# A hybrid encoder trunk with a product-key expert mixer: the first route by one head and then in parts, attention constants waited for later, the latents' norms spread out, and 44 rows of tile 0 added on VectorE

## The chip, the core and the metric

The kernel runs on one core of a Trainium2 chip. A core has five engines, each with its own queue: TensorE (PE, matrix products and transposes), VectorE (DVE), ScalarE (ACT), GpSimd (POOL, which here also issues the gathers) and SyncE (SP, which issues the other transfers), and 16 DMA engines that move what these ask for. Engines meet only at semaphores. The metric is the device time of one launch in microseconds; less is better.

## What is computed

Two layers over 512 tokens of width 1024, all in float32. `x` is normalised and projected to 1952 columns for four groups of four heads: A (banded, with a sink), B (dense, normalised q and k, 2-D rotary), C (dilated) and D (latent attention). Then comes an expert mixer with 16384 experts:

```python
for l in range(DEPTH):
    h = rms_norm(x, g_mix[l]); z = h @ w_in[l]
    # o_a .. o_d: four kinds of attention on the columns of z
    y = concat of rms_norm(o_a) .. rms_norm(o_d)
    x = x + y @ w_out[l]
    x = x + peer_ffn(rms_norm(x, g_ffn[l]), w_q[l], sub_keys[l], u_tab[l], v_tab[l])
return rms_norm(x, g_final)

def peer_ffn(h, ...):                      # per token, 8 heads
    s1, i1 = top_k(scores of half 1, 16); s2, i2 = top_k(scores of half 2, 16)   # of 128 keys each
    best, sel = top_k(all 256 sums, 16);  eidx = i1 * 128 + i2 at sel;  gate = softmax(best)
    a = gelu(u_tab[eidx] . h);  out = sum over 8 x 16 experts of gate * a * v_tab[eidx]
```

## The kernel before

Tokens lie on the 128 partitions, so there are four tiles of 128 tokens. In each layer one program runs through these stages.

**Projections.** For each of four blocks of `w_in` (488 columns) and each tile, PE makes `z` (line 494); the sixteen results are copied out by ACT (even numbers) and DVE (odd numbers). PSUM banks go round in threes, so PE can't begin result 2 before result 1 has been copied. DVE's copies stand behind `dve.wait_ge(ld_attn, ...)` (line 1058), a wait for eight transfers of constants that SP issues after two blocks of `w_in`. Between DVE's last four copies stand `b_squares`, `b_norm`, `b_swapped` and `b_rotary` for group B.

**Attention.** 64 units (16 heads by four tiles). Per unit PE makes scores (line 569), transposes the probabilities (577) and multiplies with the values (590); DVE takes the maxima (`maxima`, 1152) and half the copies, ACT the exponentials and the other half. A dictionary `between` gives DVE extra steps at certain units: for the latents of group D the squares (line 1071), sums (1074, 1075), and at unit 8 the norm of all four tiles (`c_norm`, 1079 and 1081). PE needs them at unit 13.

**From attention to the gathers.** PE makes the output projection in eight halves (line 628) and, for tile 0, queries in blocks of four lists (`first_queries`, 646), turns them (655) and makes scores (636). A list is one half of one head's keys, so two lists are a head. `find_steps` (five steps) takes the best 16 of each list on DVE and `pick_steps` (thirteen steps) the best 16 sums of each head; the last step writes the rows' indices and lets POOL gather. These eighteen steps together are called a route here.

**Gathers.** Each tile has 128 slots (8 heads x 16 experts). What the program calls a row `n` is one slot of one tile: an indirect DMA (line 453) that brings, for each of 128 tokens, the 2048 values of one expert's `u` and `v`, 1.05 MB. The ring has six buffers in tile 0 (four in `WB`, `SPARE`, and `QK`) and eight later. For every row DVE makes the product of `u` with `h` (line 1440), ACT the gelu, weight and a diagonal matrix with it (951, 955, 961), and PE adds the weighted `v` into PSUM (749). Where `on_dve(n)` holds, DVE adds the row to `x` instead (1359), three products later (`DVE_LAG`); before, that is 24 rows, every third of 42 to 113.

**The order** of everything is written by hand. PE and ACT run `after_row(t, s)` and DVE `before_row(t, s)` at row `s` of tile `t`; these place the rest of the output projection, the queries of tiles 1 to 3 (four parts each at rows 43 to 106, line 665), routes and gates between the rows. `gates` turns a route's best sums into weights after ACT's `exponents`. Before, tile 0 is routed by two heads ahead of row 0 and six heads in rows 3 to 20, one step on every row; tile 1 by four heads in rows 78 to 95, one step on every row, and four from row 111 on at every second row; tiles 2 and 3 at every fourth row.

## Time and profile before

| | us |
|---|---|
| three timed runs | 3415.51, 3418.18 (median), 3420.77 |
| the profiled execution, its own time | 3420.65 |
| its span, first to last instruction | 3418.9 |
| PE busy, share of the span | 2837.4, 83% |
| DVE busy | 2006.3, 59% |
| ACT busy | 1227.0, 36% |
| POOL busy | 1160.6, 34% |
| gathers, share of the 16 DMA engines' span | 76.5% (1073.81 MB of 1145.99) |

The profile page gives such sums, the span in forty slices, and the chain of work that ended last. Of that chain 46% is DMA, 31% PE and 13% DVE. A trace of the same execution can be asked for any stretch: what an engine did in order of time, how long it stood idle before an instruction and what released it (in square brackets), and busy time by stretch. An engine's busy share is a mean over stages with different limits, so stages are looked at one by one. The clock given is the mean that TensorE was granted, 1.00 being 2.4 GHz and 0.50 being 1.2 GHz.

### The profile page before, as it was taken

How to read it: one execution, taken by the hardware profiler on the slowest of the kernel's cores; microseconds unless marked ns; L12 is line 12 of the kernel's file. 1: busy time of each engine (PE TensorE's matmuls, PEld its weight loads, DVE VectorE, ACT ScalarE, POOL GpSimd, SP SyncE). 2: the span in 40 equal slices, each digit the busy share in tenths (PEclk: the TensorE clock that was granted, in tenths of full speed). 3: DMA queues.
4: the chain of work that ended last, by engine and by line, in shares of the span. 5: the costliest groups of instructions: out<-in, count | busy, mean ns of one | idle time of the engine just before them, and what ended most of it. 6: DMA issues, size and time to landing. Idle time of an engine off the chain costs nothing.

```text
span 3418.9 us, 28015 instructions
## 1 busy us (share of the span) xinstructions
PE 2837.4 (83%) x7720; PEld 1270.8 (37%) x7720; DVE 2006.3 (59%) x4495; ACT 1227.0 (36%) x3714; POOL 1160.6 (34%) x1047
## 2 busy tenths in 40 slices
PE   7899898878777877787788998988787787777777
PEld 3476444423322332222245764444232233222222
DVE  1454855877755775554404648567777557755444
ACT  1254342333333333433312533423333333334333
POOL 1100243444444443333311003434445334443332
PEclk9999999999999999999998999999999999999999
DMA  4210799899999999999932117999999999999997
GB/s 174 80 50 13 268 396 406 344 408 421 421 421 421 408 422 421 421 421 421 395 112 81 50 38 284 401 387 377 410 421 421 421 421 412 421 422 422 421 421 330
DMA packets 166281, 1145.99 MB, mean 335 GB/s; under 512 B 21360, under 2 KB 21872, under 8 KB 33520
## 3 DMA queue, kind: packets, MB, share of 16 engines
q0 software_dynamic: 147456, 1073.81, 76.5%
q1 hardware_dynamic: 18672, 70.40, 5.4%
q8 instruction: 65, 1.06, 0.1%
q14 instruction: 88, 0.72, 0.1%
HBM read 1142.03 MB, written 2.10 MB: 335 GB/s over the span
## 4 chain that ended last, share of the span: by engine, by line
DMA 46%; PE 31%; DVE 13%; ACT 4%; issue 2%; POOL 1%; DVEq 1%; SPq 1%; ACTq 0%
DMA WB<-in_peer_uv_dram,SH 16%; DMA SH<-in_peer_uv_dram,SH 13%; PE BK L749 11%; DMA HT<-in_peer_uv_dram,SH 9%; DMA QK<-in_peer_uv_dram,SH 7%; PE BK L494 5%; PE BK L590 3%; DVE WB L1440 3%; PE BK L569 3%; PE BK L628 2%; PE BK L646 2%; ACT SH L961 2%; DVE SH L1440 1%; PE BK L577 1%; ACT SH L955 1%
## 5 line engine op out<-in xcount | busy, mean ns | idle before, releaser
L749 PE MATMUL BK<-WB,SH 128*128 128x512 f32 x2032 | 1018.8, 632 | 293.0 <-ACT SH L961 290.1
L453 POOL DMA_INDIRECT WB<-in_peer_uv_dram,SH x556 | 608.0, 1094 | 1400.7 <-PE BK L749 719.5
L1440 DVE CUSTOM_DVE_ANT_0 WB<-WB,H 128x1024 f32<-128x1024 f32 x556 | 676.6, 1223 | 429.8 <-DMA WB<-in_peer_uv_dram,SH 429.5
L951 ACT ACTIVATE SH<-SH 128x1 f32<-128x1 f32 x1024 | 207.5, 203 | 1572.1 <-DVE SH L1440 1571.4
L749 PEld LDWEIGHTS BK<-WB,SH 128*128 128x128 f32 x2032 | 370.3, 196 | 913.8 <-ACT SH L961 599.6
L749 PE MATMUL BK<-HT,SH 128*128 128x512 f32 x768 | 379.3, 618 | 82.4 <-ACT SH L961 79.6
L961 ACT ACTIVATE SH<-ID,SH 128x128 f32<-128x128 f32 x976 | 391.7, 401 | 32.8
L1440 DVE CUSTOM_DVE_ANT_0 HT<-HT,H 128x1024 f32<-128x1024 f32 x192 | 235.2, 1225 | 219.4 <-DMA HT<-in_peer_uv_dram,SH 219.4
L749 PE MATMUL BK<-SH 128*128 128x512 f32 x552 | 274.7, 621 | 74.8 <-ACT SH L961 74.4
L955 ACT ACTIVATE SH<-SH 128x1 f32<-128x1 f32 x1024 | 301.5, 294 | 34.9
L749 PE MATMUL BK<-QK,SH 128*128 128x512 f32 x552 | 270.7, 613 | 46.6 <-ACT SH L961 46.1
L453 POOL DMA_INDIRECT HT<-in_peer_uv_dram,SH x192 | 209.1, 1089 | 255.7 <-PE BK L749 244.5
L1440 DVE CUSTOM_DVE_ANT_0 SH<-SH,H 128x1024 f32<-128x1024 f32 x138 | 168.9, 1224 | 146.0 <-DMA SH<-in_peer_uv_dram,SH 146.0
L749 PEld LDWEIGHTS BK<-HT,SH 128*128 128x128 f32 x768 | 132.8, 190 | 324.2 <-ACT SH L961 213.8
L1440 DVE CUSTOM_DVE_ANT_0 QK<-QK,H 128x1024 f32<-128x1024 f32 x138 | 168.9, 1224 | 139.8 <-DMA QK<-in_peer_uv_dram,SH 139.5
L494 PE MATMUL BK<-WB,HT 128*128 128x488 f32 x512 | 214.9, 581 | 19.0 <-DVE SH L981 19.0
L453 POOL DMA_INDIRECT SH<-in_peer_uv_dram,SH x138 | 149.0, 1079 | 159.9 <-PE BK L749 152.0
L453 POOL DMA_INDIRECT QK<-in_peer_uv_dram,SH x138 | 145.9, 1057 | 161.3 <-PE BK L749 141.9
L749 PEld LDWEIGHTS BK<-SH 128*128 128x128 f32 x552 | 98.2, 192 | 239.3 <-ACT SH L961 153.6
L665 PE MATMUL BK<-HT,WB 128*128 128x384 f32 x512 | 184.0, 496 | 0.0
L749 PEld LDWEIGHTS BK<-QK,SH 128*128 128x128 f32 x552 | 98.3, 191 | 201.3 <-ACT SH L961 117.6
L981 DVE COPY SH<-BK 128x512 f32<-128x512 f32 (+3 forms) x92 | 59.3, 646 | 173.2 <-PE BK L494 159.5
(149 smaller groups left out, 2477.5 us busy)
## 6 DMA issues: line engine op xcount, KB each, us to landing
WB<-in_w_q_dram SPq DMA_DIRECT2D x56, 512.0 KB, 7.8
WB<-in_w_in_dram SPq DMA_DIRECT2D x8, 1952.0 KB, 9.5
WB<-in_peer_uv_dram,SH POOLq DMA_INDIRECT x556, 14.5
QRY<-in_w_out_dram SPq DMA_DIRECT2D x2, 4096.0 KB, 12.8
QRY<-in_masks_dram SPq DMA_DIRECT2D x4, 1024.0 KB, 16.8
HT<-in_peer_uv_dram,SH POOLq DMA_INDIRECT x192, 15.3
SH<-in_peer_uv_dram,SH POOLq DMA_INDIRECT x138, 15.3
QK<-in_peer_uv_dram,SH POOLq DMA_INDIRECT x138, 15.1
```

The source lines that it names most:

```text
L453: nc.gpsimd.indirect_dma_start(out=RING[RING_AT[n]], out_offset=None, in_=table, in_offset=bass.IndirectOffsetOnAxis(ap=IDX[t % 2][:, s:s ...
L494: ins = nc.tensor.matmul(b[:, 0:ZC], HT[:, k, t * P:(t + 1) * P], WZ[c][:, k, :], start=(k == 0), stop=(k == KD - 1))
L569: nc.tensor.matmul(BK[:, t, ks], QT[0:w, i % 2, t * P:(t + 1) * P], keys[:, ks], start=True, stop=True).then_inc(s_full, 1)
L590: ins = nc.tensor.matmul(OUT[:, t, :], PT[:, u % 3, kt * P:(kt + 1) * P], v, start=(kt == key_tiles(u)[0]), stop=(kt == key_tiles(u)[-1]))
L628: ins = nc.tensor.matmul(b, HT[:, k, t * P:(t + 1) * P], WO[:, k, n * 512:(n + 1) * 512], start=(k == 0), stop=(k == KD - 1))
L646: ins = nc.tensor.matmul(b.rearrange("p (a n) -> p a n", a=QB), HT[:, k, 0:P], WQ4[(i + WQ_FROM // 4) % (WQ_SLOTS // 4)][:, :, k, :], star ...
L665: ins = nc.tensor.matmul(b[:, 0:SEQ - P], WQ[WQ_FROM + i % QB][:, k, :], HT[:, k, P:SEQ], start=(k == 0), stop=(k == KD - 1))
L749: ins = nc.tensor.matmul(YV[t % 2][:, b, :], DIAG[:, PE_ROWS[n] % NDIAG, :], RING[RING_AT[n]][:, D + b * 512:D + (b + 1) * 512], start=(s ...
L951: nc.scalar.activation(AGELU[:, s:s + 1], ADOT[:, s:s + 1], ACT.Gelu).then_inc(gelu_done, 1)
L955: nc.scalar.activation(WGT[:, s:s + 1], AGELU[:, s:s + 1], ACT.Copy, scale=GATE[t % 2][:, s:s + 1]).then_inc(w_done, 1)
L961: nc.scalar.activation(DIAG[:, PE_ROWS[n] % NDIAG, :], ID[:], ACT.Copy, scale=WGT[:, s:s + 1]).then_inc(diag_ready, 1)
L1440: v.tensor_tensor_reduce(out=u, in0=u, in1=H[:, t, :], scale=1.0, scalar=0.0, op0=ALU.mult, op1=ALU.add, accum_out=ADOT[:, s:s + 1])\
```

## The change

Five things are changed; what is computed stays.

1. DVE's waits for constants move from ahead of the projections' copies to ahead of `b_norm`. `b_swapped` joins `b_norm` after copy 11 and `b_rotary` goes after copy 13, so nothing follows the last copy.
2. The latents' sums go to units 2 and 4, variances to 5, ACT's root to 6, the inverse to 8 and the norms of the four tiles to units 9, 10, 11 and 12.
3. Tile 0's first queries come in five blocks (2, 2, 4, 4, 4 lists), and its routes are heads 0, 1, 2 to 3 and 4 to 7; tile 1's are 0 to 3 and 4 to 7. The ring begins with `SPARE` and `QK`; gathers 2 to 5 wait for the query blocks whose weights lie in their buffers.
4. Routes: heads 2 to 3 on every row from 6 to 23; heads 4 to 7 on every second row from 24 to 58; tile 1's halves on every second row from 82 to 116 and, in tile 1, from 2 to 36; tiles 2 and 3 on every third row from 46.
5. DVE adds rows 0 to 3 and, from 28 to 127, those with `n % 5` of 0 or 2: 44 rows of tile 0 instead of 24. PE's accumulation starts and stops at its own first and last row.

```diff
+FIRST_LISTS = [(0, 2), (2, QB), (QB, 2 * QB), (2 * QB, 3 * QB), (3 * QB, HC)]
+PARTS = [(0, 0, 1), (0, 1, 2), (0, 2, HALF), (0, HALF, PH), (1, 0, HALF), (1, HALF, PH), (2, 0, PH), (3, 0, PH)]
...
-    order, place, before, last = list(range(R_FIRST)), [], [], {}
+    order, place, before, last = [4, 5, 0, 1, 2, 3], [], [], {}
...
-    return 42 <= n < 114 and n % 3 == 0
+    return n < 4 or 28 <= n < SLOTS and n % 5 in (0, 2)
...
                     if ROW_BEFORE[n] is not None:
                         worked_off(pool, l, ROW_BEFORE[n])
+                    elif n == 2:
+                        full(pool, l, ("q0", 2))
+                    elif n == 4:
+                        full(pool, l, ("q0", 3))
...
-                        if s == QRY_AT + 2 * HC + 1:
-                            next_scores(1, 3, 0, HC // 2)
+                            next_scores(1, 4, 0, HC // 2)
...
-                    elif t + 1 < NT and s == 20:
-                        next_scores(t + 1, t + 4, 0, HC)
+                    elif t + 1 < NT and s == 40:
+                        next_scores(t + 1, t + 5, 0, HC)
...
-                    if u == 4:
+                    if u == 6:
                         root(l, ROOT_C, 8, LATENTS)
...
+                def b_swapped_and_norm():
+                    dve.wait_ge(ld_const, 16 * 6)
+                    dve.wait_ge(ld_attn, (l + 1) * 16 * 8)
+                    v.tensor_scalar(NSK[:], SK[:], -1.0, None, ALU.mult)
+                    b_norm()
+                    dve.drain()
+                    b_swapped()
...
-                    if i > 2 * NT:
+                    if 2 * NT < i < 3 * NT + 2:
                         dve.drain()
-                        (b_squares, b_norm, b_swapped, b_rotary)[(i - 2 * NT) // 2]()
+                        (b_squares, b_swapped_and_norm, b_rotary)[(i - 2 * NT) // 2]()
...
-                between = {0: c_squares, 1: c_sums, 2: lambda: variances([(4, 256), (4, 128)], LATENTS),
-                           6: lambda: inverse(l, ROOT_C, 8, LATENTS), 8: c_norm,
+                between = {0: c_squares, 2: c_sums_q, 4: c_sums_kv,
+                           5: lambda: variances([(4, 256), (4, 128)], LATENTS),
+                           8: lambda: inverse(l, ROOT_C, 8, LATENTS),
+                           9: lambda: c_norm((0,)), 10: lambda: c_norm((1,)),
+                           11: lambda: c_norm((2,)), 12: lambda: c_norm((3,)),
...
-                        elif s == 77:
-                            scores_here(3)
...
-                        if 3 <= s < 3 + len(rest):
-                            run(rest[s - 3:s - 2])
-                        if 78 <= s < 78 + len(halves[0]):
-                            run(halves[0][s - 78:s - 77])
-                        if s >= 111 and s % 2:
-                            run(halves[1][(s - 111) // 2:(s - 111) // 2 + 1])
+                        elif s == 81:
+                            scores_here(5)
...
+                        if 6 <= s < 6 + len(route[2]):
+                            run(route[2][s - 6:s - 5])
+                        elif 24 <= s and s % 2 == 0:
+                            run(route[3][(s - 24) // 2:(s - 22) // 2])
+                        if 82 <= s and s % 2 == 0:
+                            run(route[4][(s - 82) // 2:(s - 80) // 2])
...
                 scores_here(0)
-                for step in early:
-                    step()
-                    dve.drain()
+                run(route[0])
+                residual(2)
+                scores_here(1)
+                run(route[1])
+                residual(3)
```

Line numbers of the changed kernel are higher than those of the kernel before (on DVE the copies are L1005 instead of L981, B's rotary steps L1077 and L1079 instead of L1053 and L1055).

DVE, the end of the projections of layer 0, before: from B's inverse root to the first copy of keys (`L981 COPY QK`).

```order
L993 RECIPROCAL RST<-RST 128x24
L1038 TENSOR_TENSOR SH<-SH,RST 128x4x384
L1042 TENSOR_TENSOR SH<-SH,GQK 128x4x256
L1042 TENSOR_TENSOR SH<-SH,GQK 128x4x128
L981 COPY SH<-BK 128x488
L1049 TENSOR_TENSOR SH<-SH,ROPE 128x24x16 x4
L981 COPY SH<-BK 128x488
L1053 TENSOR_TENSOR SH<-SH,ROPE 128x4x384
L1055 TENSOR_TENSOR SH<-SH 128x4x384
L981 COPY QK<-BK 64x512
```

And after the change, the same place, from the copy ahead of the constants:

```order
L1005 COPY SH<-BK 128x488
L1084 TENSOR_SCALAR NSK<-SK 128x4
L1017 RECIPROCAL RST<-RST 128x24
L1062 TENSOR_TENSOR SH<-SH,RST 128x4x384
L1066 TENSOR_TENSOR SH<-SH,GQK 128x4x256
L1066 TENSOR_TENSOR SH<-SH,GQK 128x4x128
L1073 TENSOR_TENSOR SH<-SH,ROPE 128x24x16 x4
L1005 COPY SH<-BK 128x488
L1077 TENSOR_TENSOR SH<-SH,ROPE 128x4x384
L1079 TENSOR_TENSOR SH<-SH 128x4x384
L1005 COPY SH<-BK 128x488
L1005 COPY QK<-BK 64x512
```

The two rotary steps over 4x384 elements, which stood between the last copy of a projection and the copy of the keys, now stand ahead of that last copy, and the step on `SK`, which needs the constants, stands behind the sixth copy.

PE, from the last part of output half 2 to the scores of tile 0, before. L646 are query blocks, L655 their transposes, L636 scores, L628 the output projection.

```order
L628 MATMUL BK<-QRY,HT 128x512 x3
L646 MATMUL BK<-WB,HT 128x512 x8
L628 MATMUL BK<-QRY,HT 128x512 x2
L655 MATMUL BK<-ID,H 128x128 x4
L628 MATMUL BK<-QRY,HT 128x512 x2
L636 MATMUL BK<-SH 128x128 x4
L646 MATMUL BK<-WB,HT 128x512 x16
L655 MATMUL BK<-ID,H 128x128 x4
L636 MATMUL BK<-SH 128x128 x4
L646 MATMUL BK<-WB,HT 128x512 x8
L655 MATMUL BK<-ID,H 128x128 x4
```

After the change (L655 queries, L664 transposes, L643 scores, L635 output projection):

```order
L635 MATMUL BK<-QRY,HT 128x512 x3
L655 MATMUL BK<-WB,HT 128x256 x8
L635 MATMUL BK<-QRY,HT 128x512 x2
L664 MATMUL BK<-ID,H 128x128 x2
L635 MATMUL BK<-QRY,HT 128x512 x2
L643 MATMUL BK<-SH 128x128 x2
L655 MATMUL BK<-WB,HT 128x256 x8
L635 MATMUL BK<-QRY,HT 128x512 x2
L664 MATMUL BK<-ID,H 128x128 x2
L635 MATMUL BK<-QRY,HT 128x512 x2
L643 MATMUL BK<-SH 128x128 x2
```

The first scores now follow a block of two lists (128x256) and two transposes; a second small block follows, and the rest of output half 3 moved ahead of the large blocks.

POOL, the first gathers of layer 0, before:

```order
L453 DMA WB<-in_peer_uv_dram,SH 128x2048 [waits idx_ready]
L453 DMA WB<-in_peer_uv_dram,SH 128x2048 x3
L453 DMA SH<-in_peer_uv_dram,SH 128x2048
L453 DMA QK<-in_peer_uv_dram,SH 128x2048
L453 DMA WB<-in_peer_uv_dram,SH 128x2048 [waits row_used] x4
L453 DMA SH<-in_peer_uv_dram,SH 128x2048 [waits row_used]
L453 DMA QK<-in_peer_uv_dram,SH 128x2048 [waits row_used]
```

And after:

```order
L460 DMA SH<-in_peer_uv_dram,SH 128x2048 [waits idx_ready]
L460 DMA QK<-in_peer_uv_dram,SH 128x2048
L460 DMA WB<-in_peer_uv_dram,SH 128x2048 [waits psum_full]
L460 DMA WB<-in_peer_uv_dram,SH 128x2048
L460 DMA WB<-in_peer_uv_dram,SH 128x2048 [waits psum_full]
L460 DMA WB<-in_peer_uv_dram,SH 128x2048
L460 DMA SH<-in_peer_uv_dram,SH 128x2048 [waits row_added]
L460 DMA QK<-in_peer_uv_dram,SH 128x2048 [waits row_added]
L460 DMA WB<-in_peer_uv_dram,SH 128x2048 [waits row_added] x2
```

The first two gathers go to `SPARE` (in `SH`) and `QK`, the next four wait for two query blocks (`psum_full`), and gathers 6 to 9 wait for rows added by DVE (`row_added`) where they waited for PE (`row_used`).

DVE, four rows of tile 0 beside tile 1's first route, before (L1440 products, L1359 an added row, L1240 to L1257 steps of the route):

```order
L1440 ISA SH 128x1
L1240 MAX SH<-BK 128x8 x8
L1359 SCALAR_TENSOR_TENSOR X<-WB,SH,X 128x1024
L1440 ISA WB,SH<-WB,H 128x1024
L1440 ISA SH 128x1
L1244 MAX_INDEX SH<-SH,BK 128x8 x8
L1440 ISA WB,SH<-WB,H 128x1024
L1440 ISA SH 128x1
L1248 MATCH_REPLACE SH<-SH,BK 128x128 x8
L1440 ISA WB,SH<-WB,H 128x1024
L1440 ISA SH 128x1
L1253 MAX SH<-SH 128x8 x8
```

A step of the route stands on every one of these rows; with the change it stands on every second.

## Rows read from the trace of the kernel before

**Rows 1.** The page: GB/s moved in each of the forty slices.

```profile
GB/s 174 80 50 13 268 396 406 344 408 421 421 421 421 408 422 421 421 421 421 395 112 81 50 38 284 401 387 377 410 421 421 421 421 412 421 422 422 421 421 330
```

**Rows 2.** Stretches: window, length, busy us (instructions) by engine, clock, DMA share, GB/s.

```profile
363.70:435.70 72.00, 63.84 (x172) 29.38 (x171) 65.48 (x208) 26.57 (x74) 27.13 (x24) 1.00 0.89 330
435.70:500.30 64.60, 57.77 (x141) 25.08 (x140) 35.70 (x63) 33.47 (x91) 26.76 (x24) 0.98 1.00 401
500.30:589.70 89.40, 81.66 (x214) 40.84 (x214) 50.65 (x72) 26.87 (x90) 35.29 (x32) 0.97 1.00 403
589.70:651.10 61.40, 49.70 (x130) 24.69 (x129) 52.17 (x146) 14.93 (x51) 22.17 (x16) 0.92 0.86 336
651.10:737.40 86.30, 67.09 (x169) 30.74 (x168) 59.55 (x145) 28.57 (x90) 37.89 (x32) 0.94 0.98 392
737.40:1700.00 962.60, 768.63 (x1600) 281.62 (x1599) 584.18 (x1238) 359.65 (x1172) 405.95 (x384) 0.98 1.01 420
2348.60:2429.60 81.00, 64.71 (x169) 29.41 (x168) 59.56 (x145) 28.79 (x90) 39.39 (x32) 1.00 0.98 392
```

**Rows 3.** Start of both layers: chain (start, us, what), then PE's timeline [idle before <-releaser].

```profile
27.39 11.73 DMA QRY<-in_w_ukv_dram
...
40.00 20.37 PE BK L494 x44
...
40.00 94.03 PE BK L494 x224
...
40.00 35.51 PE L494 MATMUL BK<-WB,HT 128*128 128x488 f32 x81 [11.42 <-DVE SH L981]
...
1740.21 30.00 PE L494 MATMUL BK<-WB,HT 128*128 128x488 f32 x68 [7.55 <-DVE SH L981]
```

**Rows 4.** Timelines of DVE, POOL and PE behind the last projection of layer 0.

```profile
134.81 1.76 DVE L1053 TENSOR_TENSOR SH<-SH,ROPE 128x1536 f32<-128x1536 f32 x1
136.65 3.19 DVE L1055 TENSOR_TENSOR SH<-SH 128x1536 f32<-128x1536 f32 x1
...
147.11 3.17 DVE L1071 TENSOR_TENSOR HT<-SH 128x1536 f32<-128x1536 f32 x1
...
145.22 3.44 POOL L444 TENSOR_TENSOR SH<-SH 128x1536 f32<-128x1536 f32 x1
...
140.76 3.75 PE L569 MATMUL BK<-QK 128*128 128x256 f32 x6 [5.87 <-DVE QK L981]
```

**Rows 5.** Stretches among the first attention units, columns as in rows 2.

```profile
134.70:181.10 46.40, 32.06 (x152) 24.64 (x151) 30.61 (x82) 19.22 (x49) 13.51 (x4) 0.78 0.38 148
168.05:171.93 3.88, 0.08 (x2) 0.04 (x1) 3.48 (x13) 0.70 (x4) 0.00 (x0) 0.82 0.00 0
171.93:177.50 5.57, 5.57 (x19) 4.14 (x20) 1.74 (x6) 1.31 (x4) 0.00 (x0) 0.51 0.00 0
```

**Rows 6.** Timelines of PE, DVE and POOL at the first route of layer 0.

```profile
336.08 7.03 PE L646 MATMUL BK<-WB,HT 128*128 128x512 f32 x16
...
347.91 0.15 DVE L976 COPY TICK<-LOFF 128x1 f32<-128x1 f32 x1 [15.46 <-PE BK L636]
...
363.76 1.13 POOL L453 DMA_INDIRECT WB<-in_peer_uv_dram,SH  x1 [215.10 <-DVE SH L1312]
...
381.51 1.70 POOL L453 DMA_INDIRECT WB<-in_peer_uv_dram,SH  x1 [10.40 <-PE BK L749]
```

**Rows 7.** Products and added rows (ns min/median/max), POOL's waits (us, times), DVE around row 77.

```profile
L1440 DVE CUSTOM_DVE_ANT_0 WB<-WB,H x556: 1202/1225/1296, 371.3 to 3405.7; 128x1024 f32<-128x1024 f32 x186
...
L1359 DVE SCALAR_TENSOR_TENSOR X<-WB,SH,X x48: 1283/1284/1286, 498.8 to 2403.6; 128x1024 f32<-128x1024 f32 x48
...
  POOL WB L453: 225.6, 48
...
597.24 0.15 DVE L976 COPY TICK<-LOFF 128x1 f32<-128x1 f32 x1 [6.15 <-PE BK L636]
...
597.00:646.00 49.00, 39.66 (x94) 18.94 (x93) 46.00 (x139) 12.02 (x42) 20.72 (x15) 0.90 0.83 318
```

More of the change, by code:

```diff
@@ L1309, in rows_and_best @@
                         at = slice(h0 * TOPK, h1 * TOPK)
-                        if t == 0 and h0 == 0:
-                            full(dve, l, ("q0", NQ0 - 2))
                         v.tensor_scalar(IDX[t % 2][:, at], EIDX[:, at], LOFF[:, 0:1], None, ALU.add).then_inc(idx_ready, 1)
@@ L1347, in run @@
                         step()
-                early = find_steps(0, EARLY) + pick_steps(0, 0, EARLY)
-                rest = find_steps(2 * EARLY, PH) + pick_steps(0, EARLY, PH)
-                halves = [find_steps(0, HALF) + pick_steps(1, 0, HALF), find_steps(HALF, PH) + pick_steps(1, HALF, PH)]
-                later = {t: find_steps() + pick_steps(t) for t in range(2, NT)}
+                route = [find_steps(h0, h1) + pick_steps(t, h0, h1) for t, h0, h1 in PARTS]
                 def add_row(n):
@@ L1409, in before_row @@
                     else:
-                        if t == 1 and s < 20 and s % 2:
-                            run(halves[1][9 + s // 2:10 + s // 2])
-                        elif t == 1 and s == 23:
-                            gates(3, 1, HALF, PH)
+                        if t == 1 and s == 0:
+                            scores_here(6)
+                        elif t == 1 and s % 2 == 0:
+                            run(route[5][(s - 2) // 2:s // 2])
+                        if t == 1 and s == 41:
+                            gates(5)
+                        if s < DVE_LAG and on_dve(t * SLOTS + s - DVE_LAG):
+                            add_row(t * SLOTS + s - DVE_LAG)
                         if s == 8:
@@ L1416, in before_row @@
                         if t + 1 < NT:
-                            if s == 25:
-                                scores_here(t + 4)
-                            if s >= 26 and s % 4 == 2 and (s - 26) // 4 < len(later[t + 1]):
-                                run(later[t + 1][(s - 26) // 4:(s - 22) // 4])
-                            if s == 108:
-                                gates(t + 3, t + 1)
+                            if s == 45:
+                                scores_here(t + 6)
+                            if s >= 46 and s % 3 == 1:
+                                run(route[t + 5][(s - 46) // 3:(s - 43) // 3])
+                            if s == 104:
+                                gates(t + 5)
                         elif 15 <= s < 15 + t:
```

145 lines of the change are left out of this document (81 added, 64 removed).

## The prediction

> **What bounds the kernel now.** I read the page's forty slices first. In each of the two layers the moved bytes stand near 421 GB/s for most of the time, with two valleys down to 13 and 38 GB/s [rows 1]. So a layer is two jobs in a row. In attention the DMA engines rest, and TensorE (PE) and VectorE (DVE) set the pace. Behind it 512 rows of 1.05 MB are gathered; GpSimd (POOL) issues each when the ring buffer of the sixth (from row 128 on, the eighth) row before it is free.
>
> The second view is a table of stretches, cut where POOL has issued round numbers of gathers [rows 2]. From gather 128 on, 384 gathers take 962.6 us, 2.51 us each, at 420 GB/s and a DMA share of 1.01: no other engine can hurry them. Ahead of it, in tile 0, the cost of one is 3.00 us (24 gathers), 2.69 (24), 2.79 (32), 3.84 (16) and 2.70 (32). DVE is busy 65.48 of 72.00 us in the first of these and 52.17 of 61.40 in the fourth, the two places where it takes a step of a route on every row; DMA is down to 330 and 336 GB/s there. So a layer's time is its attention, the start of the gathers, tile 0's two bunches, and then 2.5 us a row.
>
> The third view is the timeline of PE wherever it starts after an idle time, with the chain of waits. PE stands still 11.42 us in layer 0 and 7.55 us in layer 1 ahead of line 494, released by DVE; the chain shows that DVE waited for the last attention constant, landed at 27.39 + 11.73 = 39.1 us [rows 3]. It stands still 5.87 us more after the projections, for two rotary steps of group B [rows 4], and 3.88 us among the first units [rows 5].
>
> **The change part by part.**
>
> *Constants waited for later.* DVE's copies of the projections no longer stand behind its wait for the constants, so PE's 11.42 and 7.55 us go. Late next would be the second block of `w_in`. It is issued ahead of all constants in the same queue, and even the last of these had landed at 39.1, while PE comes to the block two projections of 94.03 / 14 = 6.7 us after 40.00 - 11.42 = 28.6, at 42. I take nothing for it. Behind the idle time 44 matmuls took 20.37 us (0.463 each) against 0.409 for the 180 after them (94.03 - 20.37 = 73.66 us), so 2.4 us of slow clock go as well; layer 1 is taken alike [rows 3]. Sum 13.8 + 9.9 = 23.7 us, bounds 19 and 25. The wait now stands ahead of B's norm, when the constants have long landed.
>
> *Group B's swap and rotary two copies earlier.* They ended at 139.9, 5.1 us after 134.81, with PE waiting [rows 4]. DVE copies one projection in 13.4 us of PE's work, so 5 us more between two copies are covered. 5.1 us a layer; without that cover they would come back.
>
> *Latents' norms spread over four units, their sums over two.* The norms were one block at unit 8. PE waits 3.88 us in it, and is busy all of the 5.57 us behind it at a mean clock of 0.51, the level of 1.2 GHz, where at 2.4 they would take 2.9 [rows 5]. With four pieces of 0.8 us I expect 3 us of the idle time and 2.7 us of slow clock to go. The squares keep their 3.17 us. ACT's root comes two units later with the same table load. Bounds: DVE was busy 30.61 of the 46.40 us from 134.7 to 181.1; without the 4.95 moved, and with some 5 us of gaps, the stretch can't shrink by more than 15 us, and the rotary's 5.1 and 1 of the rest are the least. I take 5.1 + 3 + 2.7, so 11 us a layer, 22 in all.
>
> One row at this place bears on a rule. DVE's squares, L1071, start at 147.11, POOL's L444 ends at 145.22 + 3.44 = 148.66, and L1071 ends 1.62 us behind that [rows 4]. The Trainium skill, "SBUF — State Buffer", Who interferes with whom, says that a VectorE instruction with two SBUF inputs and a GpSimd instruction that reads SBUF hold each other up, one of them for the whole instruction. By that rule the squares, now begun near 141, could wait out POOL's instruction before this one, and the sum would be some 2 us a layer smaller: 3328, inside the forecast's case.
>
> *First route by one head.* A first query block of four lists takes PE 7 us, the first scores are in DVE's hands at 347.91, and the first gather goes at 363.76 after a route of two heads, 15.5 us [rows 6]. With two lists the block is half, and the transposes and scores too: scores at about 343.8. A route of one head is half of 15.5 and some 0.8 us of fixed parts: first gather near 352.8, 11 us sooner. That isn't the gain. Only two buffers are free then. Gathers 2 and 3 wait for the query block behind, PE near 357.7, and 4 and 5 for the next, near 364.5. Gather 6 waits until row 0 is added, which DVE now does ahead of its fourth product; this needs row 0's weight from ScalarE (ACT), whose order puts it behind the copies of the last query block. PE gets there at 343.4 (first scores) + 7.4 (block of two, two parts of the output projection, transposes, scores) + 6.9 + 6.9 + 0.4 + 0.5 + 6.9 = 372.4, with small waits 373.2; transposes and copies to 375.0, a table load and two short steps to 377, the addition 1.3: gather 6 at 378.4, against 381.51 [rows 6]. Three us, not eleven.
>
> *Routes at every second row, more rows on DVE.* One product and its accumulator read cost DVE 1.33 us with the gap, one added row 1.30 [rows 7]. A four-head route: in 49 us DVE was busy 46.00, of it 15 products and 5 additions 26, leaves 20; its last steps, not in this stretch, and drains make 25. Rows 6 to 23 carry a route of two heads, 24 to 58 and 82 to 116 one of four.
> Rows 6 to 24: DVE 18 x 1.33 + 15.5 + 3 (norm, residuals) = 42.5 us, 2.36 a row. PE needs 1.72 for a row's two matmuls of 128x512 (eight take 7 us [rows 6]) and half an output part, 0.86: 2.58. At 2.6, gather 24 goes at 378.4 + 46.8 = 425, against 435.7. I take 10.
> Rows 24 to 48: DVE 24 x (1.33 + 25/35 + 0.4 x 1.30) = 61.5 and 5.4 for norms, residuals, gates: 67 against 64.6. 2.4 lost.
> Rows 48 to 80: 89.4 us at a DMA share of 0.97 and more, with `w_q` reloaded beside them; DVE and PE want less. No change.
> Rows 80 to 96: DVE wanted 1.33 + 25/18 + 0.43 = 3.15 us a row and ahead of that stood 6.15 us waiting for scores asked for one row after PE was told to make them [rows 7]. Now five rows lie between, and it wants 1.33 + 0.71 + 0.52 = 2.56. At 2.75, 44 us instead of 61.4: 17.4 gained, the largest term.
> Rows 96 to 128: 86.3 us in layer 0, 81.0 in layer 1 [rows 2]; at 2.65, 84.8. 1.5 gained in layer 0, none taken in layer 1.
> Sum 26.5 + 25.0 = 51.5 us. Lower bound 10 a layer, the first stretch alone, if the later ones run into the ring's depth. Upper bound: all of 6 to 128 at 2.49 us and 20 us for the other transfers, 324 us from 378.4, gather 128 at 702 instead of 737.4: 34 a layer.
> Over tile 0, DVE has 128 x 1.33 + 44 x 1.30 + 15.5 + 50 + 12 = 305 us against the DMA's 339, so the 20 added rows (26 us) hide as a whole; PE has 34 us less.
>
> *Tiles 1 to 3.* A route at every third row wants 54 x 1.33 + 47 = 119 us of DVE in 134. Nothing, bounds -3 and +6.
>
> **Sum.** 23.7 + 22 + 51.5 = 97.2 us. The profiled execution took 3420.65 us (span 3418.9), 2.5 us over the median of the three timed runs. 3420.65 - 97.2 = 3323.5, so 3324; set against the median it would be 3321.
>
> **The rivals.**
> *The ring is too short (0.22).* A row on DVE keeps its buffer for three more products. For it: POOL stood 225.6 us ahead of gathers that waited for such rows, 4.7 us each [rows 7]. Against it: rows 48 to 80 had one in three and a full DMA. Tile 0 then gives 10 a layer: 3420.65 - 23.7 - 22 - 20 = 3355.
> *DMA-bound at once (0.18).* 34 a layer instead of 25.7, and 4 more from attention: 3303.
> *Gathers held up by additions (0.05).* The instruction of one gather took 1.13 us, that of another 1.70 [rows 6]. If each of the 20 more additions holds one up for its 1.28 us on a dry ring, 51 us come back: 3375. The Trainium skill's rule from "SBUF — State Buffer", Who interferes with whom, could do this, since an addition reads two operands from SBUF.
> *Slower: PE at 1.2 GHz in rows 43 to 107 (0.03).* With 40% of the rows taken from it PE rests more, and a rest of 3.88 us was followed by the low level [rows 5]. There a row carries a query part too, two matmuls of 384 columns, 1.29 us; at the low level 0.6 x 3.44 + 2.58 = 4.6 us against 2.8: 64 x 1.8 x 2 = 230 us more, 3554. Against: the clock was 0.97 in rows 48 to 80, where PE was busy 81.66 of 89.40 [rows 2]. Beyond 40% of these rows at the low level the kernel gets slower.
> *The change moves waits and takes none away (0.02).* Then 3418.
>
> **How the numbers follow.** The forecast, 3324 with 3308 to 3343 about it, has 0.50. A measurement of this kernel can tell 0.2%, 7 us, from no change. Only the slow clock is slower, only the last case is the same: faster 0.95, same 0.02, slower 0.03. The range takes in the forecast, the first two rivals and what scatters about them, 3300 to 3366; outside are the last three and edges, under 0.2.
>
> **What would show it.** No idle time of PE ahead of the third projection; no stall at unit 8; the first gather some 11 us sooner after attention but the seventh only 3; 16 gathers from the 80th in about 44 us; 384 after the 128th in 960 to 966. It would be wrong with a seventh gather eleven us sooner, with a PE clock under 0.8 in rows 43 to 107, or with DMA under 370 GB/s from row 48 on.

## The result, and the profile of the changed kernel

| | us |
|---|---|
| before, median of four runs | 3419.47 (3415.51 to 3423.50) |
| changed kernel, median of four runs | 3371.41 (3368.39 to 3377.47) |
| ratio, with its 95% interval | 0.9862 [0.9843, 0.9880] |
| the profiled execution, its own time and span | 3377.47, 3375.4 |

All ratios below are to the kernel before. The kernel became 48 us faster. The forecast was 97, and 3371 lies above the range. The profiled execution was the slowest of the four; against the profiled one of before it gains 43.2 us, and the steps below add up to that within 0.2.

The changed kernel's page, the forty slices' GB/s, shows where to look: the valleys are still there, and slices 5 to 8 and 25 to 28, which hold tile 0's gathers, move 334 to 405 and not 421.

```profile
GB/s 176 81 51 48 335 365 405 374 403 422 421 422 421 421 416 421 418 422 422 378 113 82 51 89 334 374 405 371 406 421 421 421 421 419 420 419 421 421 421 326
```

The stretches of [rows 2] again, cut at the same gathers (0, 24, 48, 80, 96, 128, 512). The columns are those of [rows 2]: window, length, busy us by engine, clock, DMA share, GB/s.

```profile
333.20:408.50 75.30, 68.63 (x184) 31.89 (x183) 54.76 (x150) 27.97 (x74) 29.16 (x24) 0.95 0.82 314
408.50:480.20 71.70, 54.50 (x121) 22.98 (x120) 62.04 (x172) 31.45 (x86) 29.95 (x24) 0.90 0.94 363
480.20:570.70 90.50, 78.13 (x207) 37.84 (x207) 60.21 (x87) 28.82 (x91) 39.09 (x32) 1.00 1.01 405
570.70:622.30 51.60, 42.45 (x120) 21.04 (x119) 39.60 (x108) 14.05 (x49) 20.22 (x16) 0.97 0.98 383
622.30:715.30 93.00, 65.89 (x156) 29.81 (x155) 67.69 (x119) 27.67 (x88) 40.78 (x32) 0.90 0.98 379
715.30:1676.00 960.70, 757.63 (x1587) 276.05 (x1586) 598.71 (x1309) 357.95 (x1167) 400.89 (x384) 0.98 1.01 420
```

Tiles 1 to 3 are as before. In tile 0 only the fourth stretch is shorter (51.60 against 61.40 us); the second and fifth are longer (71.70 against 64.60, 93.00 against 86.30). Counted from gather 6 to gather 128, the changed kernel takes 356.1 us and the one before took 356.0.

How much earlier than before each gather of layer 0 is issued (from POOL's timelines of both kernels, by their starts), and what the step to it gained:

| up to | earlier by, us | gained in the step | predicted |
|---|---|---|---|
| first query block (336.08, now 315.56) | 20.5 | 20.5 | 24.8 |
| gather 6 | 22.2 | 1.7 | 3.1 |
| gather 24 | 27.2 | 5.0 | 7 |
| gather 48 | 20.1 | -7.1 | -2.4 |
| gather 80 | 19.0 | -1.1 | 0 |
| gather 96 | 28.8 | 9.8 | 17.4 |
| gather 128 | 22.1 | -6.7 | 1.5 |
| gather 511 | 23.9 | 1.8 | 0 |

Layer 1 repeats it: 28.6 us more at its first gather, -7.6 to gather 6, then 5.0, -7.2, -3.5, 10.8, -7.7 and 1.1, which leaves 19.5.

**Attention.** PE's timeline of the changed kernel has no idle time in brackets ahead of the 224 matmuls behind the first two results, where [rows 3] had 11.42 us; layer 1 is alike. The first row is the first result: its 7.72 us are one more than in the kernel before (6.73), and with that the projections of layer 0 end 12.7 us earlier (13.8 predicted). Those of layer 1 gain 9.6 (9.9 predicted).

```profile
13.46 7.72 PE L501 MATMUL BK<-WB,HT 128*128 128x488 f32 x16
...
29.41 91.92 PE L501 MATMUL BK<-WB,HT 128*128 128x488 f32 x224
...
123.07 1.96 PE L576 MATMUL BK<-QK 128*128 128x256 f32 x6 [0.87 <-DVE QK L1005]
...
131.50 1.23 PE L597 MATMUL BK<-SH 128*128 128x128 f32 x4 [3.74 <-DVE SH L1005]
...
154.75 0.60 PE L549 MATMUL BK<-ID,SH 128*128 128x128 f32 x4
...
161.59 0.52 PE L584 MATMUL BK<-ID,SH 128*128 128x128 f32 x3 [1.92 <-DVE SH L1005]
```

The same places in the kernel before:

```profile
150.83 1.22 PE L590 MATMUL BK<-SH 128*128 128x128 f32 x4 [3.36 <-DVE SH L981]
...
178.28 0.60 PE L542 MATMUL BK<-ID,SH 128*128 128x128 f32 x4
...
183.79 0.52 PE L577 MATMUL BK<-ID,SH 128*128 128x128 f32 x3 [1.21 <-DVE SH L981]
```

The 5.87 us ahead of the first unit are now 0.87 [rows 4]. The stall of 3.74 us behind it is not new: it was 3.36 us, so it costs 0.4 more in layer 0, and as much in layer 1 (3.84 and 3.45). At the transposes of 154.75 the changed kernel is 23.5 us ahead (178.28 - 154.75). The units up to there have thus given 10.8 us, and 10.9 in layer 1, just what was predicted for them.

Part of it is lost right behind, where PE turns the latents and projects them. PE waits 1.92 us instead of 1.21 there and 0.33 us more for the last of the four norms, and in layer 0 a stretch at a lower granted clock follows. First the changed kernel, then the one before:

```profile
161.59:171.96 10.37, 10.37 (x37) 6.35 (x38) 2.98 (x7) 2.86 (x7) 0.00 (x0) 0.84 0.01 2
```

```profile
183.79:192.47 8.68, 8.68 (x37) 5.56 (x37) 2.97 (x7) 2.86 (x7) 0.00 (x0) 1.00 0.01 2
```

The same matmuls take 10.37 us at a clock of 0.84 and 8.68 at 1.00. Up to the end of the latents' projections layer 0 loses 3.0 us of the 10.8 again. Layer 1 has the longer wait but not the lower clock, and loses 1.3.

The stall that stayed, 3.74 us, is the latents' squares. On DVE's timeline (first fence) they take 3.92 us, and POOL's two rotary steps (second fence) run beside them.

```profile
110.86 1.76 DVE L1079 TENSOR_TENSOR SH<-SH 128x1536 f32<-128x1536 f32 x1
...
127.03 3.92 DVE L1100 TENSOR_TENSOR HT<-SH 128x1536 f32<-128x1536 f32 x1
```

```profile
125.91 3.43 POOL L445 TENSOR_TENSOR SH<-SH,ROPE 128x1536 f32<-128x1536 f32 x1
129.48 4.76 POOL L447 TENSOR_TENSOR SH<-SH 128x1536 f32<-128x1536 f32 x1
```

DVE's squares end 1.6 us after POOL's first step (130.95 and 129.34), and POOL's second step, issued inside the squares, ends 3.3 us after them (134.24): each has its own time once the other is done. The same squares beside one POOL instruction took 3.17 in [rows 4]. B's second rotary step shows the same: it took 3.19 us there, begun inside an instruction of POOL, and takes 1.76 here with POOL at rest. The Trainium skill, "SBUF — State Buffer", Who interferes with whom, says that a VectorE instruction with two SBUF inputs and a GpSimd instruction that reads SBUF contend. The trace agrees: the squares waited out POOL's first step, and POOL's second step waited out the squares.

**The first route.** POOL's and ACT's timelines at the start of the gathers.

```profile
333.26 1.12 POOL L460 DMA_INDIRECT SH<-in_peer_uv_dram,SH  x1 [199.03 <-DVE SH L1345]
...
359.26 1.68 POOL L460 DMA_INDIRECT SH<-in_peer_uv_dram,SH  x1 [11.63 <-DVE X L1390]
```

```profile
355.79 1.28 ACT L975 ACT_TABLE_LOAD   x1
357.09 0.20 ACT L975 ACTIVATE SH<-SH 128x1 f32<-128x1 f32 x1
357.38 0.29 ACT L979 ACTIVATE SH<-SH 128x1 f32<-128x1 f32 x1
```

In the changed kernel the first gather goes 30.5 us earlier, 10 more than attention gives. Gather 6 waits 11.63 us for row 0's addition, and that for its weight, which ACT makes only behind the query block's copies and a table load. So 8.3 of the 10 are lost again.

**Tile 0.** What POOL waited for from gather 24 to gather 128 (waited for: us in total, times, longest).

```profile
POOL WB L460 <- DVE X L1390: 92.1, 23, 6.2
POOL SH L460 <- DVE X L1390: 21.3, 7, 4.8
POOL QK L460 <- DVE X L1390: 20.9, 6, 4.7
```

And what DVE waited for in the same stretch.

```profile
DVE WB L1477 <- DMA WB<-in_peer_uv_dram,SH: 47.5, 39, 5.1
DVE QK L1477 <- DMA QK<-in_peer_uv_dram,SH: 15.5, 10, 3.7
DVE SH L1477 <- DMA SH<-in_peer_uv_dram,SH: 6.9, 7, 2.1
```

The two belong together. For 134 of 307 us POOL held a gather back because a buffer's row was not yet added, and for 70 us DVE stood without the row that such a gather brings. Each waits for the other in turn, and neither is busy all the time (DVE 229.5 of 306.8 us, the second to fifth stretch). The third view is the gather's own line in gathers 96 to 128 of the changed kernel, and then, in the second fence, from 1000 to 1400 us, in tiles 1 and 2.

```profile
  DVE X L1390: 46.4, 12
...
DMA to landing us min/median/max: 7.0/9.1/11.6
```

```profile
DMA to landing us min/median/max: 11.6/15.3/16.3
```

Rate times landing time is what is in flight: 32 gathers in 93.0 us at 9.1 us each are 3.1 of six buffers. In tiles 1 to 3 it is 384 in 960.7 at 15.3, or 6.1 of eight. So in tile 0 about three buffers hold rows that have landed and are multiplied, or wait for PE or for their addition, and the DMA moves 379 GB/s. Its share of 0.98 hides that.

### The profile page after: what moved, and what is told of

Its sections match the earlier page's. It is cut to its first block, busy times and chain, and to the rows that moved or that the text cites. A ratio compares the mean times of both kernels' runs of the same rounds, so it can differ in the third digit from the quotient of the medians.

```text
span 3375.4 us, 27897 instructions
## 1 busy us (share of the span) xinstructions
PE 2774.2 (82%) x7592; PEld 1239.6 (37%) x7592; DVE 2065.3 (61%) x4595; ACT 1217.2 (36%) x3686; POOL 1161.5 (34%) x1047
## 4 chain that ended last, share of the span: by engine, by line
DMA 50%; PE 28%; DVE 13%; ACT 4%; issue 2%; POOL 2%; DVEq 1%; ACTq 0%; POOLq 0%
DMA WB<-in_peer_uv_dram,SH 23%; DMA QK<-in_peer_uv_dram,SH 17%; PE BK L765 9%; DMA HT<-in_peer_uv_dram,SH 7%; PE BK L501 6%; DVE WB L1477 3%; PE BK L597 3%; PE BK L576 3%; PE BK L635 2%; DMA SH<-in_peer_uv_dram,SH 2%; DVE X L1390 2%; PE BK L655 2%; DVE QK L1477 2%; ACT SH L985 1%; PE BK L584 1%
## 5 line engine op out<-in xcount | busy, mean ns | idle before, releaser
L765 PE MATMUL BK<-WB,SH 128*128 128x512 f32 x1984 | 995.8, 632 | 298.9 <-ACT SH L985 298.3
L765 PEld LDWEIGHTS BK<-WB,SH 128*128 128x128 f32 x1984 | 357.6, 195 | 913.7 <-ACT SH L985 617.4
L985 ACT ACTIVATE SH<-ID,SH 128x128 f32<-128x128 f32 x936 | 375.6, 401 | 30.7
L765 PE MATMUL BK<-SH 128*128 128x512 f32 x496 | 253.5, 635 | 72.3 <-ACT SH L985 72.3
L460 POOL DMA_INDIRECT HT<-in_peer_uv_dram,SH x192 | 202.1, 1053 | 295.0 <-PE BK L765 283.1
L765 PE MATMUL BK<-QK,SH 128*128 128x512 f32 x496 | 252.9, 634 | 61.0 <-ACT SH L985 60.6
L765 PEld LDWEIGHTS BK<-SH 128*128 128x128 f32 x496 | 89.9, 196 | 224.8 <-ACT SH L985 148.6
L1005 DVE COPY SH<-BK 128x512 f32<-128x512 f32 (+3 forms) x92 | 59.4, 647 | 182.2 <-PE BK L501 167.1
L765 PEld LDWEIGHTS BK<-QK,SH 128*128 128x128 f32 x496 | 88.8, 195 | 211.7 <-ACT SH L985 141.5
## 6 DMA issues: line engine op xcount, KB each, us to landing
HT<-in_peer_uv_dram,SH POOLq DMA_INDIRECT x192, 15.3
```

Source lines behind the costliest of these rows:

```text
L460: nc.gpsimd.indirect_dma_start(out=RING[RING_AT[n]], out_offset=None, in_=table, in_offset=bass.IndirectOffsetOnAxis(ap=IDX[t % 2][:, s:s ...
L765: ins = nc.tensor.matmul(YV[t % 2][:, b, :], DIAG[:, PE_ROWS[n] % NDIAG, :], RING[RING_AT[n]][:, D + b * 512:D + (b + 1) * 512], start=(n ...
L985: nc.scalar.activation(DIAG[:, PE_ROWS[n] % NDIAG, :], ID[:], ACT.Copy, scale=WGT[:, s:s + 1]).then_inc(diag_ready, 1)
```

## The experiments

The theory from this profile: tile 0 is bound by how long a row holds one of its six buffers. A row for PE gives its buffer back when PE's two matmuls are done, a row for DVE three products later, and the change has 20 more of these. One rival was that DVE has too much to do in tile 0 (additions and routes), another that the DMA engines or the memory are slower there by themselves.

**Additions after two products.** No work is added or taken; on the changed kernel:

```diff
-DVE_LAG = 3
+DVE_LAG = 2
```

> The changed kernel with DVE_LAG 2 instead of 3: a row on VectorE is added after two further products, not three, so its ring buffer is free one product (some 2.5 us) sooner; no work is added or taken away. Theory 1, the ring of tile 0 is too short: rows 24 to 128 of the changed kernel kept only about 3.1 gathers in flight (32 gathers in 93.0 us, landing 9.1 us after issue, against 6.1 in flight in tiles 1 to 3). Then rows 96 to 128 fall from 93 us to 80 to 88 and tile 0 gains 8 to 18 us a layer: 3335 to 3355 us. Theory 2, VectorE has too much work in tile 0 (305 us of products, additions and routes): the order of its work doesn't matter, and the time stays within 5 us of 3371. Theory 3, the DMA engines or the memory are slower there by themselves: the same, 3371.

Measured: 3338.66 us, ratio to before 0.9768 [0.9754, 0.9781], 32.7 us less than the changed kernel. Its stretches from gather 24 on, by the same cuts:

```profile
406.10:472.10 66.00, 51.60 (x120) 21.69 (x119) 59.45 (x167) 29.86 (x79) 30.89 (x25) 0.94 0.97 392
472.10:560.00 87.90, 77.89 (x203) 37.41 (x202) 59.85 (x88) 29.25 (x93) 38.83 (x32) 0.99 1.01 416
560.00:607.30 47.30, 44.01 (x125) 22.24 (x124) 39.58 (x107) 14.25 (x47) 20.72 (x16) 0.96 1.01 414
607.30:693.10 85.80, 63.12 (x153) 28.26 (x152) 68.54 (x122) 28.18 (x90) 42.94 (x33) 0.88 1.00 413
```

Each is shorter, by 5.7, 2.6, 4.3 and 7.2 us, with DVE as busy as in the changed kernel (227.4 against 229.5 us). In the last one landing takes 9.6 us, 3.6 in flight instead of 3.1, and 413 GB/s instead of 379. The buffers' time is what bound these stretches; DVE's amount of work did not, and the DMA engines are not slow there by themselves. Nor did the gathers' own instructions get shorter: POOL spent 133.4 us on those from 24 to 128, in the changed kernel 130.2.

**Fewer rows on DVE.** Two versions of the changed kernel:

```diff
-    return n < 4 or 28 <= n < SLOTS and n % 5 in (0, 2)
+    return n < 4 or 42 <= n < 114 and n % 3 == 0
```

> The changed kernel with 28 rows of tile 0 on VectorE instead of 44: rows 0 to 3 as in the change, and the 24 rows of the kernel before (every third of 42 to 113). Theory 1, the ring: rows 28 to 41 and 114 to 127 no longer keep buffers for three products; rows 24 to 48 gain 4 to 7 us and rows 96 to 128 gain 5 to 8 a layer, 3345 to 3358 us. Theory 2, VectorE's load: 16 additions of 1.3 us less, the same sign, 10 to 20 us a layer at the most where VectorE is the bound. Rival, TensorE is the bound: 16 rows more on it in tile 0 cost up to 27 us a layer: 3371 to 3420.

```diff
-    return n < 4 or 28 <= n < SLOTS and n % 5 in (0, 2)
+    return n < 4
```

> The changed kernel with only rows 0 to 3 on VectorE. Theory 1, the ring: the stretches without query parts (rows 28 to 42, 108 to 128) get as good as can be, and rows 43 to 107 are then bound by TensorE, 1.72 + 1.29 = 3.01 us a row, 193 us for 64 against some 185 in the changed kernel. In all 3350 to 3375 us. If rows on VectorE cost nothing (theory 3) it is slower than the changed kernel by the TensorE bound alone, 3380 to 3400.

Measured: with 28 added rows 3354.25 us, 0.9813 [0.9800, 0.9827]; with four 3366.66, 0.9848 [0.9834, 0.9861]. The 16 rows more, after three products, are thus a loss of 17 us. The version with four rows can't be told from the changed kernel, as the intervals overlap. With four, rows 28 to 43 take 41.6 us instead of 47.6, but rows 48 to 80, where PE also makes queries, take 95.7 instead of 90.5; PE is full there:

```profile
470.20:565.90 95.70, 95.42 (x254) 48.25 (x255) 48.09 (x84) 33.69 (x107) 37.93 (x32) 1.00 1.00 399
```

So after three products additions are worth having only where PE would be the bound.

**The parts alone, on the kernel before.** First the wait for the constants, then the whole part on attention (with the rotary steps, norms and sums as in the change), with nothing of the gathers:

```diff
+                    dve.wait_ge(ld_const, 16 * 6)
+                    dve.wait_ge(ld_attn, (l + 1) * 16 * 8)
+                    v.tensor_scalar(NSK[:], SK[:], -1.0, None, ALU.mult)
...
-                dve.wait_ge(ld_const, 16 * 6)
-                dve.wait_ge(ld_attn, (l + 1) * 16 * 8)
-                v.tensor_scalar(NSK[:], SK[:], -1.0, None, ALU.mult)
```

> The kernel before with one part of the change: VectorE's wait for the constants stands ahead of group B's norm instead of ahead of the copies of the projections. Everything else is as before. If the 11.42 and 7.55 us of idle TensorE and the slow clock behind them go, and nothing downstream takes them back: 19 to 24 us less than before, 3396 to 3401. If the DMA traffic of the gathers or a later wait takes them up: under 10 us less.

```diff
-                    if u == 4:
+                    if u == 6:
...
-                    if i > 2 * NT:
+                    if 2 * NT < i < 3 * NT + 2:
...
-                        (b_squares, b_norm, b_swapped, b_rotary)[(i - 2 * NT) // 2]()
+                        (b_squares, b_norm_and_swapped, b_rotary)[(i - 2 * NT) // 2]()
...
-                between = {0: c_squares, 1: c_sums, 2: lambda: variances([(4, 256), (4, 128)], LATENTS),
-                           6: lambda: inverse(l, ROOT_C, 8, LATENTS), 8: c_norm,
+                between = {0: c_squares, 2: c_sums_q, 4: c_sums_kv,
+                           5: lambda: variances([(4, 256), (4, 128)], LATENTS),
+                           8: lambda: inverse(l, ROOT_C, 8, LATENTS),
+                           9: lambda: c_norm((0,)), 10: lambda: c_norm((1,)),
+                           11: lambda: c_norm((2,)), 12: lambda: c_norm((3,)),
```

> The kernel before with the whole attention part of the change (constants waited for later, group B's rotary steps two copies earlier, the latents' sums and norms spread) and nothing of the routes, the ring or the rows on VectorE. The constants alone gave 23.1 us. Mine by the traces: the first query block of layer 0 came 20.5 us sooner in the changed kernel, 12.8 of it by the projections and 7.7 by the units; two layers of 20.5 make 3418 - 41 = 3377 us, 3373 to 3381, so that routes, ring and rows together gave the changed kernel only some 6 us. The prediction's terms (23.7 + 22) would be 3372. If the attention part gives less than 30 us (3388 and more), the gathers' part gave the rest.

Measured: 3394.98 us (0.9929 [0.9916, 0.9943]), 23.1 less than before on the same chip; and 3378.04 (0.9876 [0.9861, 0.9891]), 40.4 less. So the rotary steps and norms are worth 17.3. What the changed kernel has beyond this, all of its edits to routes, queries and gathers, comes to 5 to 8 us, by the ratios and by the medians. The two intervals overlap, so it may as well be nothing; in the profiled executions the stretch behind the first query block gains 3.4 us in layer 0 and 0.2 in layer 1. It was predicted at 51.5.

**Routes on every row again**, on the changed kernel (heads 4 to 7 in rows 24 to 41, tile 1's first half in rows 82 to 99):

```diff
-                        elif 24 <= s and s % 2 == 0:
-                            run(route[3][(s - 24) // 2:(s - 22) // 2])
-                        if 82 <= s and s % 2 == 0:
-                            run(route[4][(s - 82) // 2:(s - 80) // 2])
+                        elif 24 <= s:
+                            run(route[3][s - 24:s - 23])
+                        if 82 <= s:
+                            run(route[4][s - 82:s - 81])
```

> The changed kernel with two routes packed again: heads 4 to 7 of tile 0 a step on every row from 24 to 41 instead of every second to 58, and tile 1's first half on every row from 82 to 99. Same work, same rows on VectorE, waits of three products. If bunched steps on VectorE are what held rows 80 to 96 up before, this costs 3.84 against 3.2 us a row there and again at 24 to 42, less what rows 42 to 58 and 99 to 116 get back: 8 to 20 us a layer, 3388 to 3410 us. If only the length of the ring matters and not where the steps lie: within 6 us of 3371.

Measured: 3387.87 us (0.9910 [0.9894, 0.9925]), 16.5 more. Rows 28 to 43 take 53.0 us (47.6), rows 80 to 96 55.3 (51.6). So with 44 added rows spreading the routes was a real gain, of about what the 16 more additions cost. Here DVE's amount of work is a bound of its own. In rows 28 to 43, with a step on every row, DVE is busy for 49.06 of 53.00 us and waits 1.6 us for rows to land; in the changed kernel it is busy for 41.08 of 47.60 and waits 5.2.

```profile
417.00:470.00 53.00, 36.21 (x77) 15.02 (x76) 49.06 (x142) 18.76 (x52) 17.84 (x16) 0.84 0.82 307
```

A step of the route between the products that an addition waits for must also lengthen the time that its buffer is held. How much of the 16.5 us is due to that no run separates.

**A ring of five in tile 0**, all else as changed:

```diff
-    order, place, before, last = [4, 5, 0, 1, 2, 3], [], [], {}
+    order, place, before, last = [4, 5, 0, 1, 2], [], [], {}
...
-            order = list(range(R_FIRST, R)) + order
+            order = [3] + list(range(R_FIRST, R)) + order
```

> The changed kernel with a ring of five buffers in tile 0 instead of six (the fourth buffer in WB joins at row 128). No work changes. Theory 1, the ring is the bound of tile 0: the wait behind a buffer stays, some 12 us a turn, so a turn of five instead of six makes rows 24 to 128 up to a sixth slower, 20 to 50 us a layer: 3410 to 3470 us. If VectorE's load or the memory is the bound there: 3371 to 3381.

Measured: 3473.74 us (1.0154 [1.0139, 1.0170]), 102 us more for one buffer, and a little beyond what was expected. Gathers 48 to 80, in which the changed kernel had a DMA share of 1.01, take 107.0 us instead of 90.5:

```profile
496.90:603.90 107.00, 86.93 (x218) 42.77 (x217) 63.36 (x91) 30.16 (x96) 36.67 (x32) 0.93 0.94 358
```

Their landing takes 8.2 us, so 32 / 107.0 x 8.2 = 2.5 are in flight. No engine is full there: PE is busy for 86.93 of 107.00 us, DVE for 63.36. That six are too few is shown in one direction; a ring of seven was not tried, since the other two buffers lie in `HT`, which PE still reads in tile 0.

**Thirty added rows after two products**, a version from what was learnt (additions only where PE carries queries too):

```diff
-    return n < 4 or 28 <= n < SLOTS and n % 5 in (0, 2)
+    return n < 4 or 43 <= n < 108 and n % 5 in (0, 2)
...
-DVE_LAG = 3
+DVE_LAG = 2
```

> The changed kernel with DVE_LAG 2 and 30 rows on VectorE: 0 to 3 and the 26 of rows 43 to 107 with n % 5 of 0 or 2, where TensorE carries the queries. By theory 1 the two gains of e1 (32.7 us) and e2 (17.2 us) overlap, as both shorten what a row on VectorE holds in rows 28 to 42 and 108 to 127: 3328 to 3340 us. If a later bound takes over (TensorE or VectorE), 3338 or more.

The same without rows 0 to 3:

```diff
-    return n < 4 or 28 <= n < SLOTS and n % 5 in (0, 2)
+    return 43 <= n < 108 and n % 5 in (0, 2)
...
-DVE_LAG = 3
+DVE_LAG = 2
```

> e8 (DVE_LAG 2, 30 rows on VectorE) without rows 0 to 3 on it: TensorE adds them. The seventh gather then waits for TensorE, which comes to its rows only behind the last query block and its scores (357 us in the changed kernel, where row 0's weight was there at 357.7 too). So it should go within 3 us of the same time and the whole stay within 5 us of 3335; if rows 0 to 3 on VectorE are what starts the gathers early, 8 us or more are lost in two layers.

Measured: 3335.49 us (0.9756 [0.9742, 0.9769]) and 3340.96 (0.9773 [0.9758, 0.9788]). The first is the fastest kernel of this study, 84 us under before and 36 under the changed one; the intervals of this one and of the version with 44 rows and two products overlap. Once a row is added after two products, 14 rows more or less hardly matter, where after three 16 rows were 17 us. Without rows 0 to 3 on DVE the median is 5 us higher, but these intervals overlap too. In the traces of these two, gathers 0 to 6 take 26.0 us against 27.2, and gathers 24 to 48 62.9 against 65.7 (62.8 against 64.2 in layer 1); why the latter differ stays open.

**Two products on the routes and rows of before.** On the version with the part on attention alone:

```diff
-DVE_LAG = 3
+DVE_LAG = 2
```

> The kernel before with the attention part of the change (3378 us) and DVE_LAG 2: routes, ring order and the 24 rows on VectorE as before. Theory 1 says that each of the 24 rows holds its buffer one product less: rows 42 to 119, of which a stretch is at the rate of the DMA engines anyhow, gain 3 to 9 us a layer, 3360 to 3372 us. If this reaches 3345 or less, the one-line change is worth more than the new routes; if it stays at 3378, the shorter wait needs the 44 rows to matter.

Measured: 3362.50 us (0.9835 [0.9822, 0.9849]), 15.5 less than with three. With 24 added rows in a layer a product sooner is worth 15.5 / 48 = 0.32 us a row, with 44 rows 32.7 / 88 = 0.37. So with the routes and rows of before, too, part of tile 0 was bound by it. And the routes' part, at 5 to 8 us with three products, is worth 3362.5 - 3338.7 = 24 with two.

**After one product**, with 44 rows and with 30:

```diff
-DVE_LAG = 3
+DVE_LAG = 1
```

> The changed kernel (44 rows on VectorE) with DVE_LAG 1: a row is added directly behind its own product, so VectorE stands some 0.7 us waiting for ScalarE's weight each time, 44 x 0.7 = 31 us a layer of VectorE's time, but the buffer is free another product sooner. Theory 1 alone: 3320 to 3335 us. With VectorE's wait as a new bound in rows 24 to 58 and 82 to 116: 3345 to 3365.

> DVE_LAG 1 with the 30 rows of e8. Fewer rows pay the wait for the weight: 3325 to 3338 us if the ring is still the bound, 3338 to 3350 if VectorE's waiting takes its place.

Measured: 3355.11 us (0.9813 [0.9798, 0.9828]) and 3346.95 (0.9789 [0.9774, 0.9804]), both slower than with two. DVE's waits from 356 to 412 us of the first of them, and then PE's first matmuls for rows, in that version and, in the last fence, in the changed kernel, tell why:

```profile
DVE X L1390 <- ACT SH L979: 15.4, 4, 12.1
```

```profile
369.97 6.29 PE L765 MATMUL BK<-WB,SH 128*128 128x512 f32 x8 [11.88 <-ACT SH L985]
```

```profile
364.55 3.78 PE L765 MATMUL BK<-WB,SH 128*128 128x512 f32 x4 [4.01 <-ACT SH L985]
```

The addition now comes before ACT has made the weight, DVE waits for it, and all products queue behind. The 12.1 us are the wait for row 0's weight, which ends just ahead of gather 6. With the products of rows 1 to 4 behind it, PE begins its first row 13.1 us after gather 6 (356.83) instead of 5.3, and gathers 6 to 24 take 54.9 us instead of 49.3. Later rows wait 18 us more for their weights, over 28 waits, and gathers 48 to 80 and 96 to 128 are 2.8 and 1.6 us slower than with two products. Only gathers 80 to 96 are better still. They take 45.0 us, at 420 GB/s:

```profile
568.20:613.20 45.00, 39.49 (x118) 20.30 (x117) 37.79 (x104) 12.78 (x43) 18.58 (x17) 1.00 1.02 420
```

## Why the prediction was wrong

**Constants: right.** Predicted 23.7 us, measured 23.1 by itself. In the changed kernel 22.3 of it shows at the end of the projections, as the first result of layer 0 took a microsecond longer.

**Rotary steps and latents: the gain right, a loss behind it left out.** Predicted 22 us, measured 17.3. The rotary's 5 us came (5.87 idle to 0.87), and so did the rest, up to the transposes at 154.75: with the rotary's, 10.8 and 10.9 us in the two layers. What the sum had at nothing stands behind: at the latents' projections 3.0 and 1.3 us are lost again, to a longer wait and in layer 0 to a lower clock. The traces show these losses, and no run took them away. "The squares keep their 3.17 us" failed too, they grew to 3.92, but the idle time of PE there grew by only 0.4 us. The Trainium skill's rule ("SBUF — State Buffer", Who interferes with whom), by which the squares could wait out POOL's instruction, was given 2 us a layer, 3328 in all; the trace agrees with it in kind, and not in that size, for the squares had waited for POOL before the change as well.

**First route: right in its mechanism.** First gather 10 us sooner than attention alone gives (11 predicted). Gather 6 keeps 1.7 of it (3 predicted).

**The failed step is the way in which tile 0 was costed from row 24 on.** It asked for each stretch which engine has most to do in a row, and took that for its time: "Rows 24 to 48", "Rows 80 to 96" with 2.75 us a row, "Rows 96 to 128" with 2.65, and "305 us against the DMA's 339, so the 20 added rows (26 us) hide as a whole". DVE's sum was not far off (busy 284 us, without waits, in the five stretches), and it was no answer. From row 24 to 128 the prediction had a gain of 16.5 us, and layer 0 lost 5.1. The 20 rows hold a buffer for three products, and in six buffers that left 3.1 for the DMA. The largest term shows it best. Rows 80 to 96 were to take 44 us; they took 51.6 with three products, 47.3 with two and 45.0 with one. The route's bunch was gone as predicted, and the buffers' time stood in its place. Only where a route is bunched, in the version with a step on every row, was DVE's work the bound.

**The rival was there, with 0.22.** It named the cause, a row on DVE that keeps its buffer for three more products, and POOL's 225.6 us of waits [rows 7]. It was set aside by "rows 48 to 80 had one in three and a full DMA". That was a DMA share of 1.00 at 403 GB/s, beside transfers of `w_q` (the 0.97 that the prediction gives stands in the clock's column); in rows 96 to 128 a share of 0.98 went with 392 [rows 2]. Both are under the 420 of the later tiles. It also left too much of the gain, 10 us a layer where 4 at the most came. It took the first stretch's gain as the floor, and left out that the additions could make later stretches worse than before. The sign of error that it named, DMA under 370 GB/s from row 48 on, was too low a mark to see it: the stretches are at 405, 383 and 379.

**The other rivals.** DMA-bound at once was not seen. PE at 1.2 GHz neither: the clock is 1.00, 0.97 and 0.90 in these stretches. Gathers are held up, though by the product behind an addition (below), and not as a main cause: two products instead of three, with as many additions and no less time in the gathers' instructions, give 32.7 us back. Tiles 1 to 3: 960.7 us, as predicted.

## What to carry to other kernels

Where transfers go through a ring of buffers, cost a change by how long each buffer is held, from issue over landing and use to release, and not only by what each engine has to do. Rate times landing time gives how many are in flight. Compare it with the ring, and compare GB/s, not the DMA share, with the best stretch of the same kernel. When work moves to an engine that gives its buffer back later, move the release forward too: here the same change is worth some 33 us more with one constant changed.
